# Loading own tokens, value weights and output-weight rows during the value stage of a hybrid encoder layer

## The diff under test

SyncE's program of loads gets another order, and some loads another place. The own tokens `xo` are issued ahead of the value stage's first gate tile, as soon as the value weights are split. A third output-weight row goes into free columns of `v_nat` (`EARLY` 3 for 2). Two further rows (`MIDDLE`) go into the slots of `keep`, once the last scans that use them are done, and `wout` keeps three rows. Value group 0 is issued behind the last scores, value group 1 behind the last transposes and ahead of the three rows left. Gate tiles 6 and 7 are issued later in the order. The loads of down rows 0 and 1 now wait until TensorE has used the two rows in `keep`, which their buffers overlap. Nothing of the arithmetic changes.

```diff
--- before.py
+++ after.py
@@ -80,7 +80,9 @@
 
 MIX_JOB = ["PW0", "PW1", "POOL0", "POOL1", "AV0", "AV1", "AV2", "AV3"]
 MIX_ORDER = (2, 3, 4, 0, 5, 1, 6, 7)
-EARLY = 2
+EARLY = 3
+MIDDLE = 2
+LATE = KT - EARLY - MIDDLE
 
 
 LAST = GRP * (NG - 1)
@@ -176,7 +178,7 @@
             w_hi = sb(w, "w_hi", [P, KT, D_ATTN], F32R)
             w_lo = sb(w, "w_lo", [P, KT, D_ATTN], F32R)
         with ExitStack() as w:
-            wout = sb(w, "wout", [P, KT, D])
+            wout = sb(w, "wout", [P, LATE, D])
         down_hi = sb(ctx, "down_hi", [P, GRP, D], F32R)
         down_lo = sb(ctx, "down_lo", [P, GRP, D], F32R)
         with ExitStack() as w:
@@ -218,7 +220,7 @@
             squared var_ready root_ready rstd_ready ones_rounded diag_ready row_ready row_read ones_set own_scaled own_ready own_read sig_done u_done halo_set conv_ready
             pool_mean job_ready z_ready z_read stick_done tr_ready tr_read at_zero
             ln_centred ln_squared ln_scaled ln_affine swish_done
-            x1_ready x1_added x1g_done x1_squared sum2_set x1_high x1_low sum2_ready var2_ready root2_ready rstd2_ready
+            rows_used x1_ready x1_added x1g_done x1_squared sum2_set x1_high x1_low sum2_ready var2_ready root2_ready rstd2_ready
             col_ready col_set gate_ready gate_read taps_done gelu_done val_high val_low val_ready val_scaled
             valT_ready inner_done inner_high inner_low down_high down_low down_done
             y_ready fin_squared fin_part fg_halved y_gained fin_root fin_rstd act_step dve_step pool_step""".split()
@@ -326,11 +328,17 @@
 
             return v_nat[:, 2 * n:2 * n + 2, D_ATTN:]
 
+        def middle_rows(n):
+
+            return keep[:, EARLY + MIDDLE - 1 - n, :]
+
         def out_weights(n, j):
 
             if n < EARLY:
                 return early_rows(n)[:, j // PAIRS, (j % PAIRS) * P:(j % PAIRS + 1) * P]
-            return wout[:, MIX_ORDER[n], j * P:(j + 1) * P]
+            if n < EARLY + MIDDLE:
+                return middle_rows(n)[:, j * P:(j + 1) * P]
+            return wout[:, n - EARLY - MIDDLE, j * P:(j + 1) * P]
 
         def own_bank(j):
 
@@ -424,25 +432,35 @@
             def load_down(f):
                 if f >= 4:
                     wait_down_low(sp, f - 4)
+                elif f < 2:
+                    sp.wait_ge(s["rows_used"], MIDDLE)
                 load("down", f % 4, down_rows(f), io["down_w"][f])
 
 
-            for t in range(TT - 1):
+            sp.wait_ge(s["w_low"], 2 * KT)
+            load("xo", 0, xo[:], io["xT"][:, :, S - EXT:].rearrange("k p t -> p k t"))
+            for t in range(TT - 2):
                 sp.wait_ge(s["job_ready"], JOB[f"V{t}"] + 1)
                 load_gate(t)
-                if t % 2 == 1 and t < 2 * EARLY:
+                if t % 2 == 1:
                     k = MIX_ORDER[t // 2]
                     load("wout", k, early_rows(t // 2), io["wout"][k].rearrange("p (h c) -> p h c", h=2))
+            sp.wait_ge(s["stick_done"], HEADS)
+            load("wout", MIX_ORDER[EARLY], middle_rows(EARLY), io["wout"][MIX_ORDER[EARLY]])
+            sp.wait_ge(s["z_ready"], HEADS + 1)
+            sp.wait_ge(s["k_low"], 2 * PAIRS)
+            load_val(0)
+            sp.wait_ge(s["stick_done"], HEADS + 1)
+            load("wout", MIX_ORDER[EARLY + 1], middle_rows(EARLY + 1), io["wout"][MIX_ORDER[EARLY + 1]])
+            sp.wait_ge(s["job_ready"], JOB["V6"] + 1)
+            load_gate(TT - 2)
             sp.wait_ge(s["tr_ready"], 2 * (HEADS + 1))
-            sp.wait_ge(s["w_low"], 2 * KT)
-            load("xo", 0, xo[:], io["xT"][:, :, S - EXT:].rearrange("k p t -> p k t"))
-            load_val(0)
+            load_val(1)
             sp.wait_ge(s["job_ready"], JOB["V7"] + 1)
-            for k in MIX_ORDER[EARLY:]:
-                load("wout", k, wout[:, k, :], io["wout"][k])
+            for n in range(EARLY + MIDDLE, KT):
+                load("wout", MIX_ORDER[n], wout[:, n - EARLY - MIDDLE, :], io["wout"][MIX_ORDER[n]])
+            load_gate(TT - 1)
             sp.wait_ge(s["job_ready"], JOB["AV3"] + 1)
-            load_gate(TT - 1)
-            load_val(1)
             wait_job_read_out(sp, "AV2")
             wait_job_read_out(sp, "AV3")
             load("fg", 0, fg[:], io["final_g"].to_broadcast((P, D)))
@@ -757,6 +775,8 @@
                              skip_group_check=True)
                     if n == KT - 1 and j % 2 == 1:
                         ins.then_inc(s["x1_ready"], 1)
+                if EARLY <= n < EARLY + MIDDLE:
+                    ins.then_inc(s["rows_used"], 1)
 
             weighted_values(0)
             pointwise(0)
```

## What the kernel has to compute

```python
h = rmsnorm(x, norm1_g[l])
proj = h @ w_in[l]
c_a, c_g, p_in, q, k, v = jnp.split(proj, split_at, axis=-1)
y_conv = conformer_conv(c_a, c_g, ...)
y_pool = multiscale_pool(p_in, pool_w[l], pool_scale[l])
y_attn = stick_breaking_attention(heads(q), heads(k), heads(v))
mix = jnp.concatenate([y_conv, y_pool, y_attn], axis=-1)
x = x + mix @ w_out[l]
h2 = rmsnorm(x, norm2_g[l])
val, gate = jnp.split(h2 @ ffn_up[l], 2, axis=-1)
gate = jax.nn.gelu(causal_dwconv(gate, ffn_dw_w[l], ffn_dw_b[l]), approximate=False)
x = x + (val * gate) @ ffn_down[l]
# after the layer
return rmsnorm(x, final_g)
```

## Baseline

| what | value |
|---|---|
| time, median of 3 runs | 276.34 us (lowest 276.26) |
| span of the profiled execution (core 0) | 276.5 us |
| spans of cores 0 to 7 | 276.5, 267.9, 272.1, 267.2, 267.9, 273.0, 267.2, 271.1 us |
| core 0: PE, DVE, ACT busy | 264.3, 184.0, 141.2 us |
| core 0, value stage 82 to 95 us | DMA share 0.27, 99 GB/s |
| core 0, value stage 110 to 123 us | DMA share 0.25, 82 GB/s |
| core 0, 137 to 151 us | PE busy 10.63 of 14 us, DMA share 0.97, 290 GB/s |
| core 3, 137 to 151 us | PE busy 14.00 of 14 us, DMA share 1.00, 308 GB/s |
| core 0, 151 to 166 us | TensorE's granted clock 0.89 of 2.4 GHz |

### Profiler output for the unedited kernel

How to read it: one execution, slowest core, us unless ns; L and a number is a source line. 1 busy time by engine, 2 the same in 40 slices (tenths; PEclk the granted TensorE clock), 3 DMA queues, 4 the chain that set the end, 5 groups by cost and what they waited for, 6 DMA issues and landing times.

```text
span 276.5 us, 4207 instructions; the slowest of 8 cores (267.2 to 276.5 us)
## 1 busy us (share of the span) xinstructions
PE 264.3 (96%) x1658; PEld 229.6 (83%) x1658; DVE 184.0 (67%) x318; ACT 141.2 (51%) x224; POOL 28.6 (10%) x44
## 2 busy tenths in 40 slices
PE   7899999999999999999994999999999999999991
PEld 7688888899977888878894999899889888989880
DVE  1867233696799999964200177678787987877863
ACT  3856671824025667657510356192654466445733
POOL 1106200447170000000000012000000000000000
PEclk9799999999999999999999799999999999999998
DMA  5999999769022304220399699996988999991002
GB/s 139 316 280 295 297 298 327 277 152 326 0 76 72 126 32 152 78 76 16 109 306 308 200 341 295 337 366 216 375 331 274 338 335 330 377 273 55 2 0 76
DMA packets 18915, 59.29 MB, mean 214 GB/s; under 512 B 2000, under 2 KB 4432, under 8 KB 18256
## 3 DMA queue, kind: packets, MB, share of 16 engines
q1 hardware_dynamic: 18608, 58.75, 65.0%
q10 hardware_dynamic: 288, 0.27, 0.3%
HBM read 58.49 MB, written 0.52 MB: 213 GB/s over the span
## 4 chain that ended last, share of the span: by engine, by line
PE 90%; DMA 7%; ACT 1%; issue 0%; DVE 0%; SPq 0%; DVEq 0%; ACTq 0%
PE psum L546 38%; PE psum L552 16%; PE psum L784 14%; PE psum L616 7%; DMA wout<-in_wout 5%; PE psum L755 4%; PE psum L674 3%; PE psum L648 2%; DMA x_raw<-in_xT 2%; PE psum L715 1%; PE psum L813 1%; PE psum L660 1%; PE psum L584 0%; PE psum L682 0%; PE psum L651 0%
## 5 line engine op out<-in xcount | busy, mean ns | idle before, releaser
L1272 DVE TENSOR_TENSOR val_lo<-val_raw,val_hi 128x1024 fp32r<-128x1024 f32 (+1 forms) x24 | 26.0, 1131 | 31.1 <-ACT val_hi L1037 31.1
L784 PE MATMUL psum<-x1g,gate_w 128*128 128x130 f32 x352 | 41.3, 275 | 0.0
L784 PEld LDWEIGHTS psum<-x1g,gate_w 128*128 128x128 f32 x352 | 40.6, 191 | 0.5
L552 PE MATMUL psum<-x_hi,w_hi 128*128 128x512 f32 x64 | 25.2, 404 | 1.9 <-ACT x_hi L888 1.9
L546 PE MATMUL psum<-w_hi,x_hi 128*128 128x512 f32 x64 | 26.1, 408 | 0.0
L552 PE MATMUL psum<-x_lo,w_hi 128*128 128x512 f32 x64 | 25.5, 399 | 0.0
L552 PE MATMUL psum<-x_hi,w_lo 128*128 128x512 f32 x64 | 25.4, 397 | 0.0
L546 PE MATMUL psum<-w_hi,x_lo 128*128 128x512 f32 x64 | 25.1, 392 | 0.0
L546 PE MATMUL psum<-w_lo,x_hi 128*128 128x512 f32 x64 | 25.0, 390 | 0.0
L1037 ACT ACTIVATE val_hi<-val_raw 128x1024 fp32r<-128x1024 f32 (+1 forms) x24 | 21.6, 975 | 0.0
L1246 DVE TENSOR_TENSOR_SCAN keep<-keep 128x1024 f32<-128x1024 f32 (+1 forms) x9 | 20.3, 2255 | 0.0
(11 more groups left out here) (172 smaller groups left out, 514.7 us busy)
## 6 DMA issues: line engine op xcount, KB each, us to landing
gate_w<-in_gate_w SPq DMA_DIRECT2D x22, 512.0 KB, 10.7
val_raw<-in_val_w SPq DMA_DIRECT2D x5, 2048.0 KB, 12.4
own_w<-in_own_w SPq DMA_DIRECT2D x10, 512.0 KB, 15.0
down_raw_a<-in_down_w SPq DMA_DIRECT2D x10, 512.0 KB, 5.3
down_raw_b<-in_down_w SPq DMA_DIRECT2D x10, 512.0 KB, 6.3
x_raw<-in_xT SPq DMA_DIRECT2D x16, 256.0 KB, 7.5
wout<-in_wout SPq DMA_DIRECT2D x6, 512.0 KB, 16.3
wk_raw<-in_wk SPq DMA_DIRECT2D x8, 256.0 KB, 7.7
```

The costliest lines, as they stand in the source:

```text
L552: return mm(bank[PAIRS * h + c].rearrange("p (t n) -> p t n", n=P), (w_hi, w_lo)[a][:, k, c * P:(c + 1) * P], (x_hi, x_lo)[b][:, HT * h:HT ...
L784: ins = mm(bank[4 + m % 2][:, i * 256:i * 256 + EXT], gate_w[:, (f + i) % TT, k, :], x1g[:, k, :], start=(k == 0 and i == 0), stop=(k == K ...
L1272: tt(val_lo[:, k, 0:n], val_raw[:, g % 2, k, 0:n], val_hi[:, k, 0:n].bitcast(F32), ALU.subtract).then_inc(s["val_low"], 1)
```

## Forecast, written ahead of the run

TensorE was taken to bound every core nearly throughout, with the slowest, core 0, setting the time through its wait for output-weight rows. Sum: 276.34 - 5.35 = 271.0 us, 1.9% faster; range 270.1 to 272.7.

## Measured

New time over old: 0.983, so faster.

The changed kernel took 271.19 us (median, 270.63 to 271.61) against 276.3 us for the kernel before. The ratio is 0.983, 95% interval 0.980 to 0.986: faster by 1.7%. One of the four executions of the kernel before took 290.68 us in a slower state of the chip; ratios here are of the fast executions alone, so they differ a little from the quotient of the medians.

What follows compares the result with a forecast made beforehand.

Steps and rivals of the forecast that it cites:

- the gain that was predicted: Core 0, last value product to first gate product: wait for weight rows and slower matmuls behind it cost 29.05 - 23.70 = 5.35 us.
- What leaves the stretch leaves the end: Behind the stretch up to the gate products, cores 0 and 3 need the same 110.6 us, so nothing more is hidden there.
- The second value group in front of the last three rows still fits: Before the output projection on core 0: 2 MB issued ahead of the last three rows fits, some 4 us to spare.
- The strongest way to the other side: Second value group holds core 0's last three rows until after 165 us, some 6 us late: 277.5 us; no separate chance given.
- The rows are late for what stands in front of them in the queue: Before the output projection: all six rows queue behind own tokens and 2 MB of values, landing about 14.3 us after 136.8.
- The start of core 0, 3.96 us behind core 3, is not touched: Core 0 ends its last value product 3.96 us behind core 3; the change leaves this lag and the first weights as they were.

Runs made afterwards that it cites:

- row part alone: Changed kernel with only its row moves kept; own tokens and value group 0 back in front of the rows left, group 1 behind the weighted values: 287.58 us against 293.03.
- token and value part alone: Kernel before with only the moves of own tokens and value groups; two early rows and six left as before: 287.64 us against 293.03.

## Review

### Why the prediction was right, and where it was lucky

**The main cause.** In the kernel before, the slowest core's TensorE waited for output-weight rows at the start of the output projection. From the end of the last value product to the first gate product that core took 29.05 us. With the change it takes 23.70 us, as every core does, and no DMA is in that part of its chain. The difference, 5.35 us, is the gain that was predicted; measured were 276.3 - 271.2 = 5.1 us. Of it 3.5 us were idle time, as the first row landed 14.3 us after the end of the last value product and was wanted after 10.7 us, and some 1.8 us were slower matmuls behind it, at a granted clock of 0.74 on average over the 4 us from 150 us on, part of it at 1.2 instead of 2.4 GHz. With the rows at hand the instructions on TensorE are the same as before.

**"What leaves the stretch leaves the end": right.** Behind the stretch core 0 took 276.5 - 165.86 = 110.6 us before and 269.7 - 158.86 = 110.8 us after. The later issue of gate tiles and down rows cost nothing there.

**"The second value group in front of the last three rows still fits": right.** On core 0 they landed 10.4 to 13.4 us after their issue and the first was wanted after 18.2 us; the prediction gave it some 4 us to spare, and it had 5 to 8. The strongest way to the other side, the rows late by some 6 us behind that group, did not come. Even with both value groups, 4 MB, issued directly ahead of these rows, no core waited; they landed 14.3 to 19.5 us after their issue.

**"The rows are late for what stands in front of them in the queue": right, but only half of the rule.** In the kernel before, putting the rows in front of value group 0, with nothing else changed, removed the wait for the rows and yet left the time where it was (ratio 0.997, 0.992 to 1.002). Group 0 then landed last, and TensorE waited 1.6 to 4.2 us for the residual adds, which stand behind the split of group 0 into its halves in VectorE's program. With group 0 behind the third of the six rows, again with nothing else changed, the kernel took 271.18 us, ratio 0.980 (0.974 to 0.987); that is no slower than the whole change, which took 272.94 us beside it. So the cause of the lost time was not how many bytes were left for this stretch, nor one load alone, but an order in which one load landed after its own time of need. The change put it right by moving 4 MB of loads out of the stretch (own tokens, group 0, three rows) and 2 MB, group 1, with gate tile 7 behind the rows, into it, and had more means than it needed. Its row part alone removed the wait (287.58 us against 293.03 on a chip with a lower clock, ratio 0.982, 0.973 to 0.990), and so did its token and value part alone (287.64 us against the same 293.03, without an interval).

**"The start of core 0, 3.96 us behind core 3, is not touched": right of the change, but the starting point was mixed.** The prediction kept this lag in its sum. The sum took the loss of 5.35 us from the profile, whose span was 276.5 us, and subtracted it from the median of 276.34 us. In the changed kernel the measured time is 1.8 us above the longest span of its own execution (271.61 against 269.8 us). In a later comparison an execution of the kernel before with a longest span of 276.5 us took 278.3 us. So the profile was probably of an execution some 2 us slower than the median; its own time is not on record. Part of that is the start, which differs between executions. In the profile of the changed kernel the last core ended its last value product only 2.5 us behind the first. The first 156 key products took 37.23 us on core 0 before and 35.72 us after, at a granted clock of 0.86 and 1.00 from 8 to 20 us. This is not the change, since a second profile of the changed kernel has a core with 37.24 us and a span of 271.3 us. That comparison gave 272.94 us for the changed kernel. So it is luck that the forecast of 271.0 us came within 0.2 us: the loss on the slowest core of a median execution is not known, and the start is a matter of the execution, which the sum did not count on. With the start as in the profile, core 0 alone would have had a span of 276.5 - 5.35 = 271.15 us and a time near 273 us, the 272.94 us of the second comparison.

### What to carry to other kernels

List for every load of a full queue when it is wanted, including by engines off the critical path whose program order stands in front of something that TensorE needs, and issue in the order of these times. This can give the whole gain of moving loads to an earlier stage, without buffers for it. Where cores share memory bandwidth, look at all of them: here the core of a pair that came later to a burst of loads got its rows later, and it set the time. Take a loss and the time that it is subtracted from out of the same execution.

### What the runs showed of the hardware

In the kernel before, one core of each pair waited and the other did not, in the profile, and in six later executions on another chip one span of each pair was 2 to 9 us above the other. In the profile the earlier core of the first pair moved 448 GB/s for 4 us, while the other moved 65, and in the next 4 us they moved 330 and 297. With the wait gone the eight spans lie within 267.2 and 269.8 us, where they had been spread from 267.2 to 276.5.

The first key products can run at a lower granted clock on one core of an execution and not in the next: 37.2 us against 35.7 us for the same 156 matmuls, behind a first input that landed 7.4 to 7.6 us after the start in either case. The granted clock from 8 to 20 us was 0.86 with the first and 1.00 with the second. It moves the time of the whole kernel by 1.5 us, almost a third of the gain studied here.
